# A hybrid S5 and RG-LRU layer on 8 cores: another order of the S5 stage, 16 instead of 13 gate units of branch b in it, and the GLU units one period earlier

## What was changed

Sixteen `zb` units are placed in S5 instead of 13, and `zc` has 8 instead of 11 (none in period 8; one in each of periods 2 to 6, two in period 7). Ahead of the last half step `z` 1 2 stand five `zb` units in a row instead of one, and two follow it. The first half step `z` 0 0 stands ahead of `kv` (the fp32 products of the Toeplitz kernel) instead of behind it. The GLU units (1, 1), (0, 2), (1, 2) are taken in periods 1, 2, 3 instead of 2, 3, 4; in period 1 VectorE does its share after `cast(1)`, in the others after the second tap as before.

```diff
--- before.py
+++ after.py
@@ -67,10 +67,10 @@
             self.prior = (sem, 1)
 
 
-ZBS = 13
-ZCS = (0, 2, 1, 1, 1, 2, 2, 2, 0)
+ZBS = 16
+ZCS = (0, 1, 1, 1, 1, 1, 1, 2, 0)
 GLU_Z = {(0, 2): (0, 0), (1, 2): (1, 0)}
-GLU_REC = {2: (1, 1), 3: (0, 2), 4: (1, 2)}
+GLU_REC = {1: (1, 1), 2: (0, 2), 3: (1, 2)}
 
 
 def zb_at(stage, a, b):
@@ -176,8 +176,8 @@
     yield "bct", 2, 0
     yield "bct", 3, 0
     yield "cc", 4, 0
+    yield "z", 0, 0
     yield "kv", 0, 0
-    yield "z", 0, 0
     yield "za", 2, 0
     yield "za", 3, 0
     for q in range(4):
@@ -195,19 +195,20 @@
     yield "shout", 0, 0
     yield from zb_at("zb", 0, 1)
     yield "z", 1, 1
-    yield from zb_at("zb", 1, 4)
+    yield from zb_at("zb", 1, 3)
     yield "y", 0, 1
-    yield from zb_at("zb", 4, 5)
+    yield from zb_at("zb", 3, 4)
     yield "z", 0, 2
-    yield from zb_at("zb", 5, 8)
+    yield from zb_at("zb", 4, 7)
     yield "glu", 0, 0
-    yield from zb_at("zb", 8, 9)
+    yield from zb_at("zb", 7, 12)
     yield "z", 1, 2
+    yield from zb_at("zb", 12, 14)
     yield "y", 1, 1
     yield "shout", 0, 1
-    yield from zb_at("zb", 9, 12)
+    yield from zb_at("zb", 14, 15)
     yield "glu", 1, 0
-    yield from zb_at("zb", 12, ZBS)
+    yield from zb_at("zb", 15, ZBS)
     if who == "act":
         yield "glu", 0, 1
         yield "ub", 0, 0
@@ -1243,7 +1244,7 @@
 
                 tap(0, 0)
                 tap(0, 1)
-                if k in GLU_REC:
+                if k in GLU_REC and k > 1:
                     glu(*GLU_REC[k])
                 tap(0, 2)
                 tap(1, 0)
@@ -1254,6 +1255,8 @@
                     e.scalar_tensor_tensor(out=ig[so], in0=ig[so], scalar=1.0, in1=xc[so], op0=ALU.add, op1=ALU.mult).then_inc(s_g1, 1)
                 tap(1, 2)
                 cast(1)
+                if k == 1:
+                    glu(*GLU_REC[k])
                 tap(2, 0)
                 tap(2, 1)
                 tap(2, 2)
```

## What the kernel has to compute

```python
h = rmsnorm(x, ln_g)
proj = h @ w_in                                  # 1024 -> 5120 columns
u_a, z_a, u_b, z_b, g_a, g_b = split(proj)       # 512, 512, 1024, 1024, 1024, 1024
y_a = gelu(s5_mixer(u_a))                        # complex diagonal scan
y_a = y_a * sigmoid(y_a @ w_glu + b_glu)
p_a = (y_a * silu(z_a)) @ w_pa
xc = causal_conv(u_b)                            # width 4
y_b = rglru(xc)                                  # r, i = sigmoid(block-diagonal products); h = a*h + g
p_b = (y_b * silu(z_b)) @ w_pb
m = sigmoid(g_a) * p_a + sigmoid(g_b) * p_b
out = rmsnorm(x + m @ w_out)
```

## Baseline

| | |
|---|---|
| time, median of 3 runs | 618.6 us (618.35 to 619.44) |
| profiled execution, its own time | 617.68 us |
| its span, slowest core | 616.0 us (cores 611.4 to 616.0) |
| TensorE busy | 528.7 us (86%) |
| VectorE busy | 451.1 us (73%) |
| ScalarE busy | 321.7 us (52%) |
| chain that ended last, by engine | TensorE 54%, VectorE 25%, issue 9%, ScalarE 6%, DMA 4% |

### Its profile

The page is one execution under the profiler, slowest core; times in us unless marked ns, Lnnn a source line. Parts: engine busy times, 40 slices in busy tenths (PEclk is TensorE's granted clock), DMA queues, the critical chain, the costliest instruction groups (busy, mean ns, idle before and its releaser), DMA issues.

```text
span 616.0 us, 10440 instructions; the slowest of 8 cores (611.4 to 616.0 us)
## 1 busy us (share of the span) xinstructions
PE 528.7 (86%) x3737; PEld 334.1 (54%) x3744; DVE 451.1 (73%) x589; ACT 321.7 (52%) x409; POOL 66.8 (11%) x116
## 2 busy tenths in 40 slices
PE   0268889898929889997999999599999999999994
PEld 0245578565516556554566656256666666655442
DVE  3587983999997668998999999857444444447775
ACT  3698480464305579996999999921111010123342
POOL 4501010020000001110111202101100310000000
PEclk9999995998967999997999999789999999999998
DMA  8977382067114043021131121105712771102884
GB/s 198 293 250 132 80 158 53 1 108 143 18 17 101 12 112 52 1 35 19 18 52 18 22 39 27 17 10 121 179 26 39 107 136 49 36 1 102 296 302 154
DMA packets 26467, 54.44 MB, mean 88 GB/s; under 512 B 3792, under 2 KB 11120, under 8 KB 26416
## 3 DMA queue, kind: packets, MB, share of 16 engines
q0 software_dynamic: 10048, 17.35, 18.7%
q1 hardware_dynamic: 15792, 35.86, 18.6%
q10 hardware_dynamic: 576, 0.56, 0.3%
HBM read 57.43 MB, written 13.14 MB: 115 GB/s over the span
## 4 chain that ended last, share of the span: by engine, by line
PE 54%; DVE 25%; issue 9%; ACT 6%; DMA 4%; SPq 1%; DVEq 0%; ACTq 0%
PE slot L622 21%; PE slot L768 10%; PE slot L758 9%; PE slot L749 5%; DVE R L1232 5%; DMA ybz_w<-x_all 4%; PE slot L656 4%; DVE R L1271 3%; DVE R L1263 2%; PE slot L674 2%; DVE R L1254 2%; DVE R L1188 1%; DVE R L1189 1%; PE slot L725 1%; DVE R L1171 1%
## 5 line engine op out<-in xcount | busy, mean ns | idle before, releaser
L622 PE MATMUL slot<-hT,ring 128*128 128x352 bf16 x1536 | 253.4, 323 | 19.9 <-ACT R L932 7.8
L622 PEld LDWEIGHTS slot<-hT,ring 128*128 128x128 bf16 x1536 | 152.7, 101 | 110.7 <-issue 25.9
L939 ACT ACTIVATE R<-slot 128x704 bf16<-128x704 f32 x24 | 18.2, 757 | 118.4 <-PE slot L622 112.8
L1232 DVE SCALAR_TENSOR_TENSOR R<-slot,fvec,R 128x704 f32<-128x704 f32 (+1 forms) x72 | 68.0, 951 | 13.1 <-ACT R L895 5.0
L758 PE MATMUL slot<-ybz_w,ring 128*128 128x352 bf16 x384 | 61.2, 312 | 0.0
L656 PE MATMUL slot<-hT,ring 128*128 128x356 bf16 (+2 forms) x384 | 60.6, 311 | 0.0
L768 PE MATMUL slot<-R 128*128 128x512 bf16 (+1 forms) x266 | 58.7, 379 | 0.3
L1333 POOL DMA_DIRECT2D ring<-w_in_h x40 | 21.4, 537 | 289.8 <-PE slot L622 162.7
L1291 DVE SCALAR_TENSOR_TENSOR R<-R,slot 128x352 f32<-128x352 bf16 x48 | 22.8, 516 | 40.4 <-PE slot L749 40.4
L656 PEld LDWEIGHTS slot<-hT,ring 128*128 128x128 bf16 x384 | 37.4, 98 | 20.0 <-issue 0.3
L758 PEld LDWEIGHTS slot<-ybz_w,ring 128*128 128x128 bf16 x384 | 37.5, 98 | 19.7
(11 more groups left out here) (181 smaller groups left out, 736.5 us busy)
## 6 DMA issues: line engine op xcount, KB each, us to landing
ring<-w_in_h POOLq DMA_DIRECT2D x40, 256.0 KB, 4.4
R<-x_all SPq DMA_DIRECT2D x17, 512.0 KB, 11.8
y_all<-R SPq DMA_DIRECT2D x9, 512.0 KB, 2.7
ybz_w<-x_all SPq DMA_DIRECT2D x8, 512.0 KB, 14.2
d_u<-R SPq DMA_DIRECT2D x3, 704.0 KB, 5.3
R<-d_u SPq DMA_DIRECT2D x24, 88.0 KB, 3.0
d_y<-R SPq DMA_DIRECT2D x3, 704.0 KB, 4.4
R<-d_y SPq DMA_DIRECT2D x24, 88.0 KB, 3.0
```

Source lines behind the costliest of these rows:

```text
L622: m = e.matmul(out[:, 512 * h:512 * h + HB], lhsT=w[:, kk, :], rhs=hT[:, kk, t0:t0 + HB], start=kk == 0, stop=kk == 7)
L1232: e.scalar_tensor_tensor(out=o, in0=tap_in(("ub", k, v), v, w), scalar=cw[w], in1=o, op0=ALU.mult, op1=ALU.add).then_inc(s_cv, 1)
```

## Expected

VectorE was taken as the limit from S5's second half step to the end of the RG-LRU, so its waits count. Terms: -3 + 1 + 6.5 - 2 = +2.5 us, giving 621.1 us, between 614.5 and 625.5.

## On the chip

The edit cost 1.0% of the run time.

The changed kernel is slower: 625.95 us (median of 4 runs, 623.86 to 626.18) against 618.84 us (4 runs), a ratio of 1.0105 with a 95% interval of 1.0084 to 1.0126; by the ratio that is 6.5 us, by the two medians 7.1 us. The profiled execution took 625.85 us, its slowest core spans 624.2 us; it is 8.2 us longer than the profiled execution of the kernel before (617.68 us). In some executions one die of the chip shows a lower granted clock and the time is longer; all times and ratios are of the others alone.

The account below looks back on a forecast made before the run.

Parts of the forecast that it names:

- The swap of `kv` and the first half step: S5: VectorE uses its 10.57 us wait for `kv`, but the next half step comes no earlier: +1 us.
- Period 1: RG-LRU period 1: GLU (1, 1) holds both slots, delaying `zc` and `ub`: +5.5 us, 1 us more by lower clock.
- The relief of period 4: RG-LRU period 4: rid of its GLU, 1.68 us on VectorE, and some of the wait around it: -2 us.
- S5's filled gap: End of S5: five units fill TensorE's 8.21 us idle; GLU (0, 1), bounded by its reload, starts at 203 us: -3 us.
- one unit less ahead of each GLU: End of S5: of the units behind the filled gap, one less stands ahead of each GLU; no separate size.
- The way to a faster time: `kv` keeps full clock: second half step some 4 us earlier, S5 gives 7 us, period 1 loses 4: near 614 us.

## Looking back

### Why the prediction had the direction right and the size too small

The kernel became slower as forecast, by 6.5 us (5.2 to 7.8) and not by 2.5; of the 618.6 us that were known before, the ratio makes 625.1 us, at the upper end of the range that was given. The main cause is two new orders that each put a product behind a PSUM slot still to be read: one GLU in period 1 of the RG-LRU (5.3 to 6.0 us) and the `kv` product behind the first half step (3.2 to 4.0 us); each figure is the difference of two measured ratios and uncertain by some 2 us. Together, 9.2 us, they outweigh the gain of the moved gate units: with both undone, and only the 16 gate units in S5 and the 8 in the periods left, the kernel took 615.30 us, a ratio of 0.9956, 2.7 us faster than before.

**The swap of `kv` and the first half step, forecast at 1 us: the step that failed.** The prediction saw that `kv` would wait for a slot that the first half step holds, and that the second half step behind it on TensorE would come no earlier. It took this for nearly free. But that wait, 2.92 us, is time in which TensorE stands, with all that precedes the second half step in its order still to do; and `kv`, which now follows this idle time, ran all of its 13.6 us at the granted clock of 0.50 (before, it followed 1.57 us of idle time, began at 1.00 and took 11.7 us). From the end of the transposes ahead of it to the first unit behind `kv`, TensorE took 19.4 us instead of 15.2: 2.9 us of wait and 1.9 us of clock, less 0.6 us elsewhere. VectorE's second half step started 4.4 us later (122.2 against 117.8 us, medians of the cores) and stayed so up to the last half step. With `kv` alone put back it started at 117.6 us, and the kernel took 620.38 us; with `kv` left behind the half step but two units put between, it started at 115.7 us, and the kernel took 620.44 us. The 10 us in which VectorE had waited for `kv` were not used: they became a wait of 11.93 us for the second half step.

**Period 1, forecast at 6.5 us: right in its mechanism, 8.4 us in size.** The forecast was that GLU (1, 1) holds both side slots (the two PSUM slots that GLU, gate and `kv` products share) until VectorE has multiplied it behind its second cast, so that the gate unit, and then the `ub` unit that the last taps need, come late. The trace shows that chain: TensorE waits 5.11 us, the gate unit takes 3.95 to 4.85 us at a clock that had fallen (0.59 granted on core 2; 2.55 us at the full clock), and VectorE waits 7.3 to 8.6 us ahead of the last taps, 1.9 before. With the GLUs put back where they were, the scan of period 1 came 8.4 us earlier. Two runs say that it is the place and not the work: with that GLU in the same period but behind the `ub` unit, and VectorE's share of it behind the last taps, the kernel took 619.11 us; with the gate unit merely put ahead of it, 622.47 us, because the GLU then waited 3.09 us for the gate unit's slot, with the `ub` unit still behind. In period 2 of the kernel before, the same GLU stands at the same place of TensorE's order and costs next to nothing (core 2, with the last taps of period 4 in the last row):

```profile
251.23 2.60 PE L725 MATMUL slot<-R,glu_w 128*128 128x352 bf16 x16
255.23 2.55 PE L622 MATMUL slot<-hT,ring 128*128 128x352 bf16 x16 [1.40 <-DVE gz_w L1008]
...
254.10 1.68 DVE L1008 SCALAR_TENSOR_TENSOR gz_w<-slot,gz_w 128x704 bf16<-128x704 f32 x2
...
262.67 3.09 DVE L1232 SCALAR_TENSOR_TENSOR R<-slot,fvec,R 128x716 f32<-128x716 f32 x3
...
314.84 3.09 DVE L1232 SCALAR_TENSOR_TENSOR R<-slot,fvec,R 128x716 f32<-128x716 f32 x3
```

There VectorE multiplies 2.9 us after TensorE has begun the GLU, not 6.9 us as in period 1 (229.35 and 236.26 us), and TensorE waits 1.40 us; the last taps, 8.6 us behind that multiply, wait for nothing. Of such waits the Trainium skill says (Perfetto Trace Analysis, section Matmuls) that independent matmul groups should rotate through PSUM banks so that the reading of one overlaps the matmuls of the next. The trace agrees from its other side: with two slots in turn, the wait of 5.11 us ends at 237.29 us, about 1 us after VectorE begins to read the GLU's two slots (236.26 us, both in 1.68 us).

**The relief of period 4, forecast at 2 us: about right.** The 8.4 us by which the scan of period 1 came earlier with the GLUs put back are 7.0 us at the scan of period 4, so 1.4 us come back, about the GLU's 1.68 us on VectorE. VectorE had no wait around it to be rid of: in the kernel before, the last taps of period 4 follow the second cast without idle time (the last row above).

**S5's filled gap, forecast at 3 us: right in its mechanism, and hidden.** The five units removed the idle time of 8.21 us and the low clock behind it, and GLU (0, 1) was then bounded by its reload, as forecast. With only the gate units moved it began on TensorE at 201.4 us instead of 205.8 (medians of the cores), 4.4 us earlier, and the scan of period 1 came 4.7 us earlier; but at the scan of period 7 only 2.7 us were left, which is what the kernel gained. The runs do not show where the rest went, so that the 3 us fit the time partly by luck. The forecast also counted one unit less ahead of each GLU; that was a miscount, since three gate units stand between the last half step and GLU (1, 0) in both orders, and one more ahead of GLU (0, 1). In the full change the half steps are 4.4 us late by then, the reload is issued at 198.4 us instead of 193.3, and GLU (0, 1) begins at 206.0 us: the gain pays for the loss in `kv`, and no more.

**The way to a faster time** that was named, `kv` at the full clock, did not occur: its stretch shows 0.50 throughout.

### What to carry to other kernels

In an in-order engine, work put into an idle time is free only if nothing that others wait for stands behind it; before moving a product forward, ask who must read its slot, when that reader gets there in its own order, and what follows on the same engine. Moving an item ahead to feed a waiting engine (VectorE's 10.57 us) gains nothing while the next item for that engine keeps its place behind the same long product. A bundle of reorderings is worth taking apart: here the part named in the change's first words was good by 2.7 us, under two others that cost 9.2 us together.

### What the runs showed of the hardware

`kv`, 64 fp32 matmuls of 32 columns, counts as busy without a break (13.50 of 13.50 us) and is yet granted 0.50 throughout; in the kernel before it was granted 1.00 for its first 2.1 us, and then 0.50 for 9.40 us of 9.40 busy. A pair took 0.61 us at the low clock and 0.39 at the high one. So here a full busy share was no sign of the high clock. The Trainium skill (TensorE: Matmul & The Clock Gate, section What's actually happening) gives two levels of the clock, 1.2 and 2.4 GHz. The two levels are what these rows show, 0.50 and 1.00.
